# Splitting the weight pieces in another order, and weaving the embedding into the merge

### What does this kernel compute?

```python
def rmsnorm(x, g):
    x32 = x.astype(jnp.float32)
    y = x32 * lax.rsqrt(jnp.mean(x32 * x32, axis=-1, keepdims=True) + EPS)
    return (y * g.astype(jnp.float32)).astype(x.dtype)
...
        x = x + jnp.concatenate([o_a, o_b, o_c], axis=-1) @ w_out[l]
        h = rmsnorm(x, norm_mlp[l])
        x = x + conv_ffn(h, w_up[l], conv_w[l], conv_b[l], w_down[l])   # D_FF = 5632
    return rmsnorm(x, norm_final)
...
        h = h + (g_attn * y_attn + g_rnn * y_rnn) @ w_out[l]
        h = h + peer_ffn(rms_norm(h, ffn_norm[l]), w_peer_q[l], peer_subkeys[l], peer_u[l], peer_v[l])
        gate = jax.nn.sigmoid(rms_norm(h, ple_norm[l]) @ w_ple_gate[l])
        h = h + gate * (p[l] @ w_ple_proj[l])
    return rms_norm(h, final_norm)
```

### What was edited?

Four things are changed. (1) Each split is two steps, `hi` (ScalarE) and `lo` (VectorE), and `pace` sets how many low halves may lag: with `most = 1`, set after the first attention and after the second and cleared in between, the buffer of a piece is marked free before buffers are handed out at its give, and the low half of a piece stands in the list behind the high half of the next one, or where the piece is taken. (2) The `early` steps now act: the first loads are issued between the four input tiles, and the first pieces are split between the norm's preparations. (3) The four embedding pieces are woven with the 16 merges, and the fence between them is gone; emb and fin reuse `work` and `acc`, so that an emb evacuation waits for the last expert's gated product. (4) `GB` reuses the ring `CB`.

```diff
--- before.py
+++ after.py
@@ -616,6 +616,7 @@
     prepare(N2, 15, xt[15])
     h2 = scale(N2)["keys"]
     fence()
+    step("pace", 1)
     st.close()
 
 
@@ -681,6 +682,7 @@
     down(*before, N4)
     prepare(N4, 15, xt[15])
     n4 = scale(N4)["keys"]
+    step("pace", 0)
     step("fence", "block2")
     st.close()
 
@@ -1030,36 +1033,29 @@
                 step("summed", i, cb, bank[4 * i + cb].ap, turn(), p - 1 + half)
                 bank[4 * i + cb].free = [("sum", i, cb)]
     N6 = prenorm("ple_norm_2", XT, 16, H, [("P", "u_done")])
-    for c in range(16):
-        s = PT.next()
-        step("merge", c, s.ap, list(s.free), xt[c])
-        xt[c] = ("merge", c)
-        s.free = [xt[c]]
-        if c:
-            prepare(N6, c - 1, xt[c - 1])
-    prepare(N6, 15, xt[15])
-    n6 = scale(N6)["keys"]
-    fence()
-    st.close()
-
-
-
-    st = ExitStack()
-    al = allocator(st)
-    emb = tiles(al(16 * S))
-    GB = Ring([Slot(al(S)) for _ in range(3)])
-    fin = tiles(al(16 * S))
+    emb, fin = tiles(work[:, 0:4096]), tiles(acc.rearrange("p i c -> p (i c)"))
+    GB = CB
     for c in range(4):
         p = piece(D["w_ple_proj"][c])
         step("take", p)
         for j in range(4):
             s = PP.next()
-            step("embed", c, j, p, s.ap, list(s.free))
+            step("embed", c, j, p, s.ap, list(s.free), [("gm", 127)])
             s.free = [("emb", 4 * c + j)]
         step("give", p)
-        tick()
-    flush()
-    N7 = prenorm("final_norm_2", XT, 16, None)
+        for k in range(4 * c, 4 * c + 4):
+            s = PT.next()
+            step("merge", k, s.ap, list(s.free), xt[k])
+            xt[k] = ("merge", k)
+            s.free = [xt[k]]
+            if k:
+                prepare(N6, k - 1, xt[k - 1])
+    prepare(N6, 15, xt[15])
+    n6 = scale(N6)["keys"]
+
+
+
+    N7 = prenorm("final_norm_2", XT, 16, None, [("tr", 15)])
     N7["dst"] = fin
     for n in range(16):
         g = GB.next()
@@ -1088,45 +1084,69 @@
         raw_free, spl_free = [None] * NRAW, [None] * NSPL
         n = {"load": 0, "split": 0, "cut": 0, "take": 0}
 
+        held, most = [], 0
+
+        def lows(left, need=-1):
+            while held and (len(held) > left or held[0] <= need):
+                p = pieces[held[0]]
+                raw_free[p["raw"]], raw_busy[p["raw"]] = ("lo", held[0]), False
+                made.append(("lo", held.pop(0)))
+
+        def load():
+            a, p = n["load"] % NRAW, pieces[n["load"]]
+            p["raw"], p["raw_free"] = a, raw_free[a]
+            raw_busy[a] = True
+            made.append(("load", n["load"]))
+            n["load"] += 1
+
+        def split():
+            b, p = n["cut"] % NSPL, pieces[n["split"]]
+            n["cut"] += 1
+            p["spl"], p["spl_free"] = b, spl_free[b]
+            spl_busy[b] = True
+            made.append(("hi", n["split"]))
+            held.append(n["split"])
+            n["split"] += 1
+            lows(most)
+
         def pump():
             moved = True
             while moved:
                 moved = False
-                if n["load"] < len(pieces):
-                    a = n["load"] % NRAW
-                    if not raw_busy[a]:
-                        p = pieces[n["load"]]
-                        p["raw"], p["raw_free"] = a, raw_free[a]
-                        raw_busy[a] = True
-                        made.append(("load", n["load"]))
-                        n["load"] += 1
-                        moved = True
+                if n["load"] < len(pieces) and not raw_busy[n["load"] % NRAW]:
+                    load()
+                    moved = True
                 if n["split"] < n["load"]:
-                    p = pieces[n["split"]]
-                    if not p["cut"]:
+                    if not pieces[n["split"]]["cut"]:
                         n["split"] += 1
                         moved = True
                     elif not spl_busy[n["cut"] % NSPL]:
-                        b = n["cut"] % NSPL
-                        n["cut"] += 1
-                        p["spl"], p["spl_free"] = b, spl_free[b]
-                        spl_busy[b] = True
-                        made.append(("split", n["split"]))
-                        raw_free[p["raw"]], raw_busy[p["raw"]] = ("lo", n["split"]), False
-                        n["split"] += 1
+                        split()
                         moved = True
+
         for s in steps:
             if s[0] == "take":
                 if n["split"] <= n["take"]:
                     pump()
                 n["take"] += 1
+                lows(most, s[1])
+            elif s[0] == "early":
+                while n["load"] <= s[1]:
+                    load()
+                while n["split"] <= s[2]:
+                    split()
             elif s[0] == "give":
-                pump()
+                if not most:
+                    pump()
                 p = pieces[s[1]]
                 if p["cut"]:
                     spl_free[p["spl"]], spl_busy[p["spl"]] = ("used", s[1]), False
                 else:
                     raw_free[p["raw"]], raw_busy[p["raw"]] = ("used", s[1]), False
+                if most:
+                    pump()
+            elif s[0] == "pace":
+                most = s[1]
             else:
                 made.append(s)
         return made
@@ -1382,7 +1402,7 @@
                                    rhs=sk[:, m * 128:(m + 1) * 128], start=True, stop=True)
                 ins.then_inc(*P.up(("score", n)))
             elif k == "embed":
-                _, c, j, p, ap, before = s
+                _, c, j, p, ap, before, kept = s
                 a = spl_ap[pieces[p]["spl"]]
                 q.wait_ge(*done(("lo", p)))
                 for x in before:
@@ -1494,7 +1514,7 @@
-            if k == "split":
+            if k == "hi":
@@ -1772,7 +1794,7 @@
-            if k == "split":
+            if k == "lo":
@@ -1632,8 +1652,10 @@
                 q.wait_ge(*done(("used", p) if j == 3 else ("emb_mm", 4 * c + j)))
+                for x in kept:
+                    q.wait_ge(*done(x))
                 e.activation(emb[:, 4 * c + j, :], ap[:, 0:S], ACT.Copy).then_inc(*A.up(("emb", 4 * c + j)))
```

More of the change, by code:

```diff
@@ L2120, in gpsimd_program @@
             k = s[0]
[L2121 to L2127, removed]
+            if k == "sq" and s[2]:
                 _, N, n, c, key, b, before = s
```

### What did one profiled run look like?

One profiled execution on the slowest core, in us unless ns is written; L12 is line 12 of the kernel. 1 busy time (PEld: TensorE's weight loads), 2 busy tenths in 40 slices (PEclk: granted clock), 3 DMA queues, 4 the chain that ended last, 5 costly groups with the idle time before them and its releaser, 6 DMA issues.

```text
span 4109.4 us, 67003 instructions
## 1 busy us (share of the span) xinstructions
PE 3919.6 (95%) x28202; PEld 3656.7 (89%) x28202; DVE 2530.1 (62%) x4344; ACT 1877.7 (46%) x2731; POOL 610.8 (15%) x474
## 2 busy tenths in 40 slices
PE   7999999999999988988999999999999999999998
PEld 6886889999999988887999999999999888888878
DVE  4454466666666677777555567777554455555555
ACT  4333345444444545555444444555444344444454
POOL 1000001000000210000000028888700000000011
PEclk9997999999999999999999999999999999999999
DMA  5432346666665554343656668888876677777744
GB/s 172 161 119 77 92 129 200 204 210 197 206 199 169 160 157 139 122 134 118 188 185 185 186 185 192 205 201 206 219 225 203 198 233 239 229 238 231 237 146 139
DMA packets 266349, 743.47 MB, mean 181 GB/s; under 512 B 60413, under 2 KB 87453, under 8 KB 265918
## 3 DMA queue, kind: packets, MB, share of 16 engines
q1 hardware_dynamic: 215358, 688.69, 53.9%
q0 software_dynamic: 50688, 50.49, 5.9%
HBM read 703.23 MB, written 35.83 MB: 180 GB/s over the span
## 4 chain that ended last, share of the span: by engine, by line
PE 76%; DVE 14%; ACT 6%; issue 2%; POOL 1%; DMA 1%; SPq 0%; DVEq 0%; ACTq 0%; POOLq 0%
PE ps L1223 52%; PE ps L1407 17%; DVE spl L1780 6%; ACT sph L1502 4%; PE ps L1232 2%; DVE t L1791 2%; PE ps L1332 1%; PE ps L1360 1%; DVE t L1702 1%; DVE t L2013 1%; PE ps L1342 1%; POOL total L2133 1%; DVE t L1973 0%; ACT t L1581 0%; DVE t L1932 0%
## 5 line engine op out<-in xcount | busy, mean ns | idle before, releaser
L1223 PE MATMUL ps<-hcat,sph 128*128 128x256 f32 x11840 | 2179.9, 286 | 68.2 <-DVE spl L1780 40.6
L1780 DVE TENSOR_TENSOR spl<-raw,sph 128x1024 fp32r<-128x1024 f32 (+2 forms) x1292 | 1543.5, 1196 | 993.3 <-ACT sph L1502 992.0
L1223 PEld LDWEIGHTS ps<-hcat,sph 128*128 128x128 f32 x11840 | 1867.3, 194 | 94.5 <-DVE spl L1780 48.8
L1223 PE MATMUL ps<-hcat,spl 128*128 128x256 f32 x5920 | 1686.1, 285 | 0.0
L1502 ACT ACTIVATE sph<-raw 128x1024 fp32r<-128x1024 f32 (+2 forms) x1292 | 1315.5, 1026 | 783.9 <-PE ps L1223 536.2
L1223 PEld LDWEIGHTS ps<-hcat,spl 128*128 128x128 f32 x5920 | 1147.7, 194 | 0.0
L1223 PE MATMUL ps<-t,sph 128*128 128x256 f32 x3488 | 633.4, 284 | 32.1 <-DVE spl L1780 15.0
L1407 PE MATMUL ps<-sph,t 128*128 128x512 f32 x2048 | 646.1, 397 | 9.6 <-DVE t L2098 9.6
L1223 PEld LDWEIGHTS ps<-t,sph 128*128 128x128 f32 x3488 | 542.2, 191 | 39.8 <-DVE spl L1780 19.8
L1223 PE MATMUL ps<-t,spl 128*128 128x256 f32 x1744 | 493.3, 283 | 0.0
L1407 PEld LDWEIGHTS ps<-sph,t 128*128 128x128 f32 x2048 | 386.0, 188 | 103.3 <-DVE t L2098 9.8
(11 more groups left out here) (245 smaller groups left out, 2335.9 us busy)
## 6 DMA issues: line engine op xcount, KB each, us to landing
raw<-in_u_dense SPq DMA_DIRECT2D x256, 512.0 KB, 4.5
raw<-in_peer_v SPq DMA_DIRECT2D x256, 512.0 KB, 4.5
raw<-in_w_up SPq DMA_DIRECT2D x176, 512.0 KB, 4.4
raw<-in_w_down SPq DMA_DIRECT2D x80, 512.0 KB, 4.4
raw<-in_w_in SPq DMA_DIRECT2D x52, 512.0 KB, 4.4
gates_scratch<-t POOLq DMA_DIRECT2D x32, 512.0 KB, 3.0
raw<-in_w_xr SPq DMA_DIRECT2D x32, 512.0 KB, 3.9
raw<-in_w_yr SPq DMA_DIRECT2D x32, 512.0 KB, 3.8
```

The source lines that it names most:

```text
L1223: ins = e.matmul(o, lhsT=a[c][:, j * 128:(j + 1) * 128], rhs=L["x"][d][:, n, :], start=k0 + j + c + d == 0, stop=k0 + j == last and c == 1)
L1780: e.tensor_tensor(l[:, 0:p["n"]], raw_ap[p["raw"]][:, 0:p["n"]], h[:, 0:p["n"]].bitcast(fp32), ALU.subtract).then_inc(*V.up(("lo", s[1])))
```

### How fast was the old version?

| what | value |
|---|---|
| time, median of 3 | 4110.88 us (4106.86 to 4115.78) |
| profiled execution, its own time | 4111.25 us |
| its span, mean granted TensorE clock | 4109.4 us, 0.975 |
| PE busy | 3919.6 us (95%) |
| DVE busy | 2530.1 us (62%) |
| ACT busy | 1877.7 us (46%) |
| POOL busy | 610.8 us (15%) |
| HBM | 180 GB/s over the span |

### What did the forecast say?

TensorE was taken to bound nearly everything. Gains of 18 us in the FFN, 5 at the start and 6 at the end sum to 29 us, which gives 4082 us, with a range from 4060 to 4103 us.

### What happened to the run time?

The kernel now needs 0.92% less time.

The kernel after took 4075.01 us (median of 4, 4065.77 to 4075.14) against 4109.77 us before (4106.86 to 4115.78). The ratio is 0.9908 with a 95% interval of 0.989 to 0.9926, so 0.9% faster. Both programs start 28202 matmuls. PE is busy 3907.3 us instead of 3919.6, while the span falls by 36.1 us, from 4109.4 to 4073.3.

What follows compares the result with a forecast made beforehand.

Steps and rivals of the forecast that it cites:

- The FFN would gain, by the order and not by the load: FFN, 640 to 1400 us: TensorE's 24.9 us of waits for low halves come from order, as VectorE is not full.
- Its size, 18 us: FFN: letting the low half lag by a piece removes the mutual wait, counted as 18 of 25 us.
- 5 us gained at the start by splitting the first pieces early: Start: two pieces (5.7 us) worked off before 26 us, but loads between input tiles delay the inputs: 5 us gained.
- 6 us gained at the end by the weaving: End: 96 embedding matmuls (11.5 us) fill the merge's gaps, but their evacuations join a busy ScalarE: 6 us gained.
- The saturated stages gain nothing: Stages from 2000 to 3950 us: TensorE is never idle from 2600 to 2800 us, so the new order gains nothing.
- The way to the other side: 2000 to 3950 us: waiting high halves delay evacuations, 0.1 us per piece, 68 us, giving 4150 us; chance of slower 0.08.

### Why was the prediction right?

The main cause of the 36 us is that the low half of a weight piece on VectorE no longer stands in the list right behind its high half on ScalarE, but behind the high half of the next piece (the lag). With the old order put back, both halves in one place and a freed buffer filled at the next give, and all else kept, the kernel took 4101.1 us, a ratio of 0.9999 to the kernel before. With the lag as the only change to the order it took 4056.36 us, 0.9881; with the other part as the only change, a freed buffer handed on to the next split at once, it took 4119.19 us, 1.0027. In the FFN VectorE had waited 206.1 us in 190 waits for high halves while its other work stood behind, and TensorE had waited 24.9 us for low halves; with the lag alone the first are gone and the second are 3.5 us, and the stage takes 934.7 us instead of 977.6. The Trainium skill, Perfetto Trace Analysis, in its section on the Tensor Engine Instruction, says that VectorE, ScalarE and GpSimd are strict FIFO; the trace agrees: VectorE stands idle for 1.62 us before a low half that starts at 1109.99 us, while the input of its next instruction, the convolution taps, is ready at 1109.01 us, and these start only behind the low half, at 1111.13.

Point by point:

- **The FFN would gain, by the order and not by the load: right.** The prediction read three windows of 200 us in which TensorE started 206 matmuls fewer than at its full rate (24.7 us), saw VectorE only 124 to 126 us busy in each, and blamed the place of the low half behind the high half. That was the mechanism: with the lag as the only change to the order the stage lost 43 us (977.9 to 934.7).
- **Its size, 18 us: the mis-sized term.** The stage became 35.3 us shorter. Three things were too small. First, only 18 of 25 us were counted as recoverable, without a reason, while from 100 to 750 us behind the stage's start the kernel after shows TensorE with no idle time at all. Second, the 25 us themselves: from 100 to 700 us behind the stage's start TensorE started 4771 matmuls before and 5036 after, 265 fewer, which at 0.119 us each (600 us for 5036) is 31.6 us. The prediction had taken its full rate from another stage (1671 in 200 us, where the FFN reaches 1679), which is 2.7 us, and its windows began 195 us behind the stage's start, which is 4.3 us. Third, some 4 us lie outside these 600 us and were not followed.
- **5 us gained at the start by splitting the first pieces early: wrong.** The first matmul came 14 us earlier, but without the early splits the kernel took 4064.02 us, a ratio of 0.99 against 0.9908 with them, so nothing was gained that shows. The step that failed is the overlap: two pieces were to be worked off in the time before 26 us and the input to be ready hardly later. TensorE waited 10.9 us for the input's own low halves, the last of which had slipped from 19.1 us at the latest to 33.5 us, behind the early splits on VectorE and the squares on ScalarE. The granted clock from 25 to 50 us was 0.74 with that gap, and 1.00 in the kernel before and in the one without early splits.
- **6 us gained at the end by the weaving: right in size, but not the weaving's alone.** The stage behind the experts became 6.7 us shorter. With the merges and the embedding apart again it took 126.7 instead of 118.4 us; of the 8 us of span, 5.4 were busy time of the same 911 matmuls, at a granted clock of 0.94 instead of 0.89, and only 2.6 idle time, while the prediction spoke of filled gaps. And with the old order of splits the weaving gave only 2.6 us there (125.1 to 122.5 us).
- **The saturated stages gain nothing: right.** Between second attention and experts the length went from 1372.9 to 1374.8 us, and the experts took 719.2 and 719.0 us.
- **The way to the other side: real, and its size too large.** The prediction feared that a high half which waits for the piece just used delays the evacuations behind it in the stages from 2000 to 3950 us, and priced it at 68 us (0.1 us for each of 680 pieces). The handing on at once does cost: alone it made the kernel 0.27% slower (4119.19 us), and beside the lag it costs 13.6 us of the length from the first product after the first attention to the last gate product, 7.6 of them in the FFN and its norms, 4.4 in the dense products up to the experts, 0.4 in the experts and 3.6 behind them, while the second attention took 2.4 us less. In the stages that the prediction named it is thus 4.8 us, and 6.7 us without the lag. The prediction's sum held nothing for it.

That the sum came out near, 4082 us forecast and 4075.01 measured, is in part luck: 17 us too little in the FFN stood against 9 us too much at the start (5 us forecast, 4.0 us lost in the two traces). And the FFN's gain is itself a difference: the lag gave 43 us there, and the handing on at once, which the sum left out, took 8 back. With the lag alone the ratio was 0.9881, which on 4109.77 us makes 4061 us, at the lower edge of the range of 4060 to 4103 us.

How the handing on costs time is seen at the last down projection of the FFN, where 16 small residuals (12 matmuls each) feed a norm. In the kernel after, ScalarE has to wait for TensorE before each high half, and the norm's squares stand behind; the timeline of ScalarE:

```profile
1378.40 0.63 ACT L1522 ACTIVATE sph<-raw 128x512 fp32r<-128x512 f32 x1 [1.23 <-PE ps L1243]
1380.13 0.63 ACT L1522 ACTIVATE sph<-raw 128x512 fp32r<-128x512 f32 x1 [1.10 <-PE ps L1243]
1380.67 0.49 ACT L1533 ACTIVATE hcat<-XT,gfa 128x256 fp32r<-128x256 f32 x1
...
1382.69 0.63 ACT L1522 ACTIVATE sph<-raw 128x512 fp32r<-128x512 f32 x1 [0.83 <-PE ps L1243]
```

and GpSimd, which adds the squares, first in the kernel after, then with the lag alone:

```profile
1384.12 0.74 POOL L2149 TENSOR_TENSOR total<-total,sqs 128x256 f32<-128x256 f32 x1 [232.72 <-ACT sqs L1547]
1384.83 0.91 POOL L2149 TENSOR_TENSOR rt<-rt,sqs 128x256 f32<-128x256 f32 x1
1385.74 1.15 POOL L2149 TENSOR_TENSOR total<-total,sqs 128x256 f32<-128x256 f32 x1
1386.85 0.92 POOL L2149 TENSOR_TENSOR rt<-rt,sqs 128x256 f32<-128x256 f32 x1
1387.73 1.19 POOL L2149 TENSOR_TENSOR total<-total,sqs 128x256 f32<-128x256 f32 x1
```

```profile
1368.12 0.74 POOL L2146 TENSOR_TENSOR total<-total,sqs 128x256 f32<-128x256 f32 x1 [231.31 <-ACT sqs L1544]
```

From there on GpSimd sets the pace: its two sums for each tile take about 2.0 us (one pair starts at 1385.74, the next at 1387.73), while 12 matmuls take 1.4 us (12 times 0.119). Its chain starts 775.2 us behind the stage's start in the kernel after (1384.12 - 608.9) and 771.9 us with the lag alone (1368.12 - 596.2). That is 3.3 of the 7.6 us. TensorE waits 10.7 us for the end of that chain instead of 6.8, and in the 50 us that begin 800 us behind the stage's start it is busy 42.1 instead of 46.3 us and starts 312 instead of 363 matmuls, at a granted clock of 0.85 instead of 0.93 (up to 750 us the two kernels started 6236 and 6239). So the 7.6 us are lost at this norm and behind it. How the 6.0 us behind this stage are lost was not followed; the same kind of delay in the other norms is likely, but only argued.

### What carries over to other kernels?

When two engines that work in order make the two halves of one thing, do not put the second half right behind the first in both lists: let it lag by one, so that the engine that waits has work that is ready. A buffer handed on earlier is no gain by itself: here the step that fills it then waited longer on its engine, with everything else of that engine behind it, so test the two apart. Here the first gave 51 us and the second took 13 to 14 of them back. Judge a "busy" TensorE by its matmuls per window, over the whole stage: 96 to 98% busy went with 4 to 6% fewer matmuls than the stage could take, and windows that missed part of the stage, set against a full rate from another one, showed a fifth too little of that loss.

### What did the runs show of the hardware?

The first attention took one of two lengths. From 200 to 600 us, in the windows (us; busy us and count of PE, PEld, DVE, ACT, POOL; granted clock; DMA share; GB/s) of the kernel after and of the one with the lag alone:

```profile
200.00:600.00 400.00, 385.51 (x2449) 314.09 (x2448) 215.45 (x597) 146.66 (x331) 0.00 (x0) 0.91 0.32 103
```

```profile
200.00:600.00 400.00, 385.53 (x2512) 314.66 (x2512) 217.83 (x602) 150.00 (x338) 0.00 (x0) 0.94 0.34 105
```

The busy time is the same to 0.02 us, but at a granted clock of 0.91 instead of 0.94 TensorE starts 63 matmuls fewer, and the stage ends some 8 us later (604.9 to 608.9 us in four traces, 596.2 to 599.2 in the other four). That one kernel takes both is read from its times alone: on one chip the kernel after took 4065.06, 4066.72, 4074.23 and 4074.95 us, but no kernel has a trace of either length. What sets the clock was not found. The difference of the two lengths is as large as the smaller terms of this study, which is why they were compared behind that stage. The Trainium skill, Perfetto Trace Analysis, section Identifying the Most-Contended Engine, advises to judge TensorE by MFU, its share of the peak arithmetic, and by the busy share of its weight loads, instead of the busy share of its matmuls. In the FFN before, the share of the weight loads (188.5 of 200 us in the worst window) was nearer to the truth than the 192.0 us of matmuls, yet 1574 matmuls of 1681 show 6.4% of room, more than either. In the expert stage, with 512 columns to each matmul, the weight loads were busy 161 of 200 us while TensorE had no idle time and its count from 3400 to 3800 us was 858 or 859 in each 200 us of every kernel, so there the share alone would show room that no change found.
